# Modulation products on four column strips of TensorE, with a summing turn into columns

**Profiler page.** How to read it: one execution, slowest core, us unless ns; L and a number is a source line. 1 busy time by engine, 2 the same in 40 slices (tenths; PEclk the granted TensorE clock), 3 DMA queues, 4 the chain that set the end, 5 groups by cost and what they waited for, 6 DMA issues and landing times. The chain is left out here.

```text
span 4588.7 us, 48174 instructions
## 1 busy us (share of the span) xinstructions
PE 4028.7 (88%) x19788; PEld 3183.8 (69%) x19788; DVE 1634.9 (36%) x2793; ACT 1369.6 (30%) x2081; POOL 1284.9 (28%) x496
## 2 busy tenths in 40 slices
PE   7998799989987999799878876999977988777997
PEld 5855588868566888576766655888865667755886
DVE  3322433233224232344545544111133555443112
ACT  3334333233433232323322223121122333333222
POOL 3303344433033443110212212222222013223443
PEclk9999899999998999886898987999998888888998
DMA  3122222221222222200111230111212010101222
GB/s 108 57 77 89 74 97 96 84 82 56 86 85 73 98 92 92 71 19 5 47 51 51 83 101 28 65 60 60 65 37 71 14 33 28 33 28 60 90 95 68
DMA packets 309519, 299.09 MB, mean 65 GB/s; under 512 B 5627, under 2 KB 306741, under 8 KB 308789
## 3 DMA queue, kind: packets, MB, share of 16 engines
q1 hardware_dynamic: 307392, 295.06, 19.7%
q10 hardware_dynamic: 1908, 0.95, 0.1%
HBM read 293.89 MB, written 2.10 MB: 65 GB/s over the span
## 5 line engine op out<-in xcount | busy, mean ns | idle before, releaser
L481 POOL TENSOR_TENSOR w_lo<-w_raw,w_hi 128x2048 fp32r<-128x2048 f32 (+3 forms) x260 | 1020.7, 3926 | 2833.6 <-ACT w_hi L184 2414.7
L530 PE MATMUL bank<-b_h,w_hi 128*128 128x512 f32 (+1 forms) x1664 | 621.2, 373 | 30.7 <-DVE b_h L1830 27.2
L531 PE MATMUL bank<-b_h,w_hi 128*128 128x512 f32 (+1 forms) x1664 | 605.6, 364 | 0.0
L532 PE MATMUL bank<-b_h,w_lo 128*128 128x512 f32 (+1 forms) x1664 | 602.9, 362 | 0.0
L184 ACT ACTIVATE w_hi<-w_raw 128x2048 fp32r<-128x2048 f32 (+3 forms) x260 | 427.2, 1643 | 555.6 <-PE bank L532 473.0
L530 PE MATMUL bank<-a_h,w_hi 128*128 128x512 f32 x1216 | 499.9, 411 | 63.5 <-issue 26.6
L532 PE MATMUL bank<-a_h,w_lo 128*128 128x512 f32 x1216 | 490.6, 403 | 0.0
L531 PE MATMUL bank<-a_h,w_hi 128*128 128x512 f32 x1216 | 488.3, 402 | 0.0
L530 PEld LDWEIGHTS bank<-b_h,w_hi 128*128 128x128 f32 x1664 | 325.6, 196 | 103.0 <-issue 35.3
L531 PEld LDWEIGHTS bank<-b_h,w_hi 128*128 128x128 f32 x1664 | 325.5, 196 | 52.2 <-issue 3.3
L532 PEld LDWEIGHTS bank<-b_h,w_lo 128*128 128x128 f32 x1664 | 325.4, 196 | 52.3
(11 more groups left out here) (311 smaller groups left out, 6767.6 us busy)
## 6 DMA issues: line engine op xcount, KB each, us to landing
w_raw<-w_in SPq DMA_DIRECT2D x48, 1024.0 KB, 5.1
w_raw<-w_mod SPq DMA_DIRECT2D x48, 1024.0 KB, 5.1
w_raw<-w_up SPq DMA_DIRECT2D x44, 1024.0 KB, 5.0
w_raw<-w_ffn_in SPq DMA_DIRECT2D x40, 1024.0 KB, 5.0
w_raw<-w_in SPq DMA_DIRECT2D x40, 512.0 KB, 3.6
w_raw<-w_down SPq DMA_DIRECT2D x16, 1024.0 KB, 5.0
w_raw<-w_ffn_out SPq DMA_DIRECT2D x16, 768.0 KB, 4.4
w_raw<-w_ffn_out SPq DMA_DIRECT2D x16, 640.0 KB, 4.0
```

The source lines that it names most:

```text
L481: pool.engine.tensor_tensor(k.wlo[slab.split % 2][:, flat], k.raw[slab.n % 2][:, flat], k.whi[slab.split % 2][:, flat].bitcast(F32), ALU.s ...
L530: nc.tensor.matmul(out, w_hi, x_hi, start=first, stop=False)
L531: nc.tensor.matmul(out, w_hi, x_lo, start=False, stop=False)
L532: return nc.tensor.matmul(out, w_lo, x_hi, start=False, stop=last)
```

**Starting point.**

| what | value |
|---|---|
| median of three runs | 4586.36 us |
| profiled execution, its own time | 4589.98 us |
| its span | 4588.7 us |
| TensorE matmul busy | 4028.7 us (88%) |
| TensorE weight load busy (overlaps matmul) | 3183.8 us (69%) |
| VectorE busy | 1634.9 us (36%) |
| ScalarE busy | 1369.6 us (30%) |
| GpSimd busy | 1284.9 us (28%) |
| mean granted TensorE clock | 0.915 |

**Reference program.**

```python
def modulation(cond, w, b):
    return jnp.split(jax.nn.silu(cond) @ w + b, N_MOD, axis=-1)
...
        ml = modulation(c[:, None, :], w_mod[l], b_mod[l])
        mc = modulation(c_ctx[None, None, :], w_mod[l], b_mod[l])
        g = norm_g[l]
        hl = adaln(xl, g[0], ml[0], ml[1])
        hc = adaln(xc, g[0], mc[0], mc[1])
```

**Modification.** The conditions are widened from 2 to 32 columns, the other 30 zero, and cleared once in the set-up. The eight matmuls of a slab go in turn to four strips of 32 columns of the array, and so to four strips of 32 rows of the bank: strip `kk % 4` takes slices `kk` and `kk + 4`. The copy takes all 128 rows of the bank instead of two. In place of the two transposes, two matmuls take the copied 128 x 128 halves as weights and a 128 x 2 constant with ones in every 32nd row, which adds the four strips and turns them into columns at once. The load of that constant is one more at the start, and the turn waits for it.

```diff
--- before.py
+++ after.py
@@ -82,6 +82,7 @@
     c = {}
     c["c_ident"] = np.eye(P, dtype=np.float32)
     c["c_ones"] = np.ones((P, P), np.float32)
+    c["c_quarters"] = (j[:, None] % 32 == np.arange(2)[None, :]).astype(np.float32)
     c["c_pair"] = (j[:, None] // HD == j[None, :] // HD).astype(np.float32)
     c["c_dist0"], c["c_dist1"], c["c_dist2"] = distances(0), distances(1), distances(2)
     before = j[None, :] < j[:, None]
@@ -323,7 +324,8 @@
     k.dist = [small(k, "dist0_c", [2 * P]), small(k, "dist1_c", [P]), small(k, "dist2_c", [P])]
     k.causal, k.causal_neg = small(k, "causal_c", [P]), small(k, "causal_neg_c", [P])
     k.zeros, k.eps, k.least = small(k, "zeros", [1]), small(k, "eps", [1]), small(k, "least", [1])
-    k.cond, k.cond_sig = small(k, "cond", [DC, 2]), small(k, "cond_sigmoid", [DC, 2])
+    k.cond, k.cond_sig = small(k, "cond", [DC, 32]), small(k, "cond_sigmoid", [DC, 2])
+    k.quarters = small(k, "quarters_c", [2])
     k.mod = [small(k, f"mod{l}", [6 * DC, 2]) for l in range(DEPTH)]
     k.lo_e = small(k, "lb_logits_e", [2, DEPTH, HGH])
     k.lb, k.lb1 = small(k, "lower_bound", [DEPTH, 2, HGH]), small(k, "one_less_bound", [DEPTH, 2, HGH])
@@ -798,7 +800,8 @@
     nc, ins = k.nc, k.ins
     act.engine.dma_start(k.ident[:], ins["c_ident"]).then_inc(k.loads["ident_in"].sem, 16)
     for dst, name in ((k.ones, "c_ones"), (k.pair, "c_pair"), (k.dist[0], "c_dist0"), (k.dist[1], "c_dist1"),
-                      (k.dist[2], "c_dist2"), (k.causal, "c_causal"), (k.causal_neg, "c_causal_neg")):
+                      (k.dist[2], "c_dist2"), (k.causal, "c_causal"), (k.causal_neg, "c_causal_neg"),
+                      (k.quarters, "c_quarters")):
         act.engine.dma_start(dst[:], ins[name]).then_inc(k.loads["masks_in"].sem, 16)
     for row, m, col, n, src in k.vector_loads:
         act.engine.dma_start(st.stage[row:row + m, col:col + n], src).then_inc(k.loads["vectors_in"].sem, 16)
@@ -1656,6 +1659,8 @@
     on, act, v = k.on["setup_dve"], k.on["setup_act"], k.nc.vector
     for sem, value in reached(k, k.vectors_ready):
         dve.wait_ge(sem, value)
+    v.memset(k.cond[:], 0.0).then_inc(on.sem, on.mark(dve, "no cond"))
+    dve.wait_ge(on.sem, on.at("no cond"))
     for j, name in enumerate(("c", "c_ctx")):
         dve.wait_ge(act.sem, act.at(f"cond{j}"))
         v.tensor_tensor(k.cond[:, :, j], k.cond_sig[:, :, j], k.vec(name, 0, DC), ALU.mult).then_inc(
@@ -1738,8 +1743,9 @@
         pe.wait_ge(sem, value)
     pe.wait_ge(k.drained[use.bank].sem, use.before)
     for kk in range(DC):
-        done = k.nc.tensor.matmul(k.bank[use.bank][0:2, 0:SLAB_F], k.cond[:, kk, :], slab.raw[:, kk, :],
-                                  start=kk == 0, stop=kk == DC - 1)
+        at = 32 * (kk % 4)
+        done = k.nc.tensor.matmul(k.bank[use.bank][at:at + 32, 0:SLAB_F], k.cond[:, kk, :], slab.raw[:, kk, :],
+                                  start=kk < 4, stop=kk >= 4, tile_position=(0, at))
     done.then_inc(k.full[use.bank].sem, k.full[use.bank].mark(pe, use.full))
 
 
@@ -1748,17 +1754,18 @@
     dve.wait_ge(k.full[use.bank].sem, use.full)
     for sem, value in reached(k, st.after):
         dve.wait_ge(sem, value)
-    k.nc.vector.tensor_copy(st.row[0:2, :], k.bank[use.bank][0:2, 0:SLAB_F]).then_inc(
+    k.nc.vector.tensor_copy(st.row[:, :], k.bank[use.bank][:, 0:SLAB_F]).then_inc(
         k.drained[use.bank].sem, k.drained[use.bank].mark(dve, use.empty))
 
 
 def tensor_mod_columns(k, pe, st):
     use, copied = st.use, st.copied
     pe.wait_ge(k.drained[copied.bank].sem, copied.empty)
+    pe.wait_ge(k.loads["masks_in"].sem, k.masks_loaded)
     pe.wait_ge(k.drained[use.bank].sem, use.before)
     for j in range(2):
-        done = k.nc.tensor.transpose(k.bank[use.bank][:, 2 * j:2 * j + 2], st.row[0:2, j * P:(j + 1) * P],
-                                     k.ident[0:2, 0:2])
+        done = k.nc.tensor.matmul(k.bank[use.bank][:, 2 * j:2 * j + 2], st.row[:, j * P:(j + 1) * P], k.quarters[:],
+                                  start=True, stop=True)
     done.then_inc(k.full[use.bank].sem, k.full[use.bank].mark(pe, use.full))
 
 
@@ -3015,7 +3022,7 @@
 
 def order_of_work(k):
     ins = k.ins
-    k.sources, k.mod_at, k.mod_done, k.masks_loaded = slab_sources(ins), 0, [[] for _ in range(DEPTH)], 16 * 7
+    k.sources, k.mod_at, k.mod_done, k.masks_loaded = slab_sources(ins), 0, [[] for _ in range(DEPTH)], 16 * 8
     lay_vectors(k)
     rows = place(k, "x_rows", AT_WORK + 16, [ST, D])
     rows_ctx = place(k, "ctx_rows", AT_WORK + 32, [CT, D])
```

**Outcome.** Faster: a run takes 1.3% less time than it did.

The changed kernel takes 4532.26 us (median of four runs, 4524.47 to 4538.60) against 4588.38 us for the kernel before, measured beside it (median of four): a ratio of 0.9867, with a 95% interval of 0.9832 to 0.9902. That is 56 us less. The profiled execution took 4538.60 us, with a span of 4537.3 us.

A forecast was written before the change was run, and what follows sets the result against it. TensorE works through its list in order, 48 slabs costing it 177.5 us; net savings of 100 us (full overlap) or 53 us (half), about 60% kept, gave 60 or 32 us, weighed to 38 us off 4586: 4548 us, range 4500 to 4607.

The forecast's parts named there:

- half overlap: Modulation slabs: only one strip's second record overlaps the next's first; slab about 2.0 us, 53 us net, 32 us kept; likeliest.
- full overlap: Modulation slabs: all four strips run side by side; slab about 1.0 us, 100 us net in all, 60 us kept.
- The price of the longer turn: Turn into columns after each slab: two short records in 0.28 us become four with full weight loads, about 0.5 us more.
- The share that reaches the end: Gate stages and recurrence: about 60% of TensorE's net saving shortens the kernel, as some turns into waits.
- the forecast's full case: Modulation slabs with all four strips overlapping: 2.1 us net per slab, 100 us in all, 60 us kept.
- two of its reasons: For keeping 60%: third slab's saving becomes a wait in the gate stages; shorter filler lengthens waits for ScalarE in the recurrence.
- the third slab's saving: First two layers: turns into a wait, since the gate slab's load needs the second slab's raw buffer; 12.1 us load and split.
- TensorE's waits for ScalarE: Recurrence: TensorE already waits for ScalarE, and shorter filler lengthens such waits; no separate size given.
- The way to a slower kernel: Modulation slabs: strips don't overlap, longer turn adds 24 us, 4610 us; slower by over 0.5% given 0.16.

**Why the direction was right and the size fell between two cases.**

A modulation slab is here the eight fp32 matmuls that multiply the two conditions with one 1 MB piece of weights; the turn brings its result into columns. These slabs are filler between pieces of attention, in the two gate stages (three slabs after each slab of gate weights), and of the recurrence.

**The main cause.** The change made the kernel 56 us faster (4588.4 to 4532.3 us) because four fp32 matmuls on four column strips run at the same time. A modulation slab of eight matmuls fell from 3.62 to 1.07 us; in one stretch of 0.18 us eight of its records were in flight where two had been. With all eight matmuls put in one strip, its 32 rows copied and turned, and everything else of the change kept, the slab took 3.64 us and the kernel 4595.4 us, as long as before (ratio 1.0005, 0.9988 to 1.0021); with two strips, 1.92 us and 4557.3 us.

**The overlap was judged too low.** The forecast of 38 us less lay between 32 us for half overlap, with the greater weight, and 60 us for full overlap; 56 us were measured. It held it likeliest that a matmul's two records, which use the same strip, would let only neighbouring strips overlap, for a slab of 2.0 us. That step failed. In the first slab of the changed kernel the records started in four waves of four: the first four within 20 ns, the next four about 0.22 us later. The kernel before puts no matmuls on different column strips side by side in the modulation, so its slabs could not have shown it. The Trainium skill, "TensorE: Matmul & The Clock Gate", section "Part 3: Packing small matmuls — row/col tiling", gives 2.38 times for three column tiles. The traces agree in kind: 1.9 times with two strips (3.64 to 1.92 us) and 3.4 times with four (3.62 to 1.07 us), here in fp32.

**The price of the longer turn came out, in part by luck.** Turning a slab's result into columns was put at 0.5 us more, from four full weight loads of 0.196 us in a row. The 48 turns rose from 13.4 to 36.3 us of TensorE, 0.48 us each. But only 0.32 us of that come from the four records with full weight loads (0.28 to 0.60 us, seen with one strip at nearly the old clock); the rest comes from turns that ran at the lower clock, which the forecast did not have.

**The share that reaches the end was about right, its reasons only in part.** By the forecast's full case, 100 us net would come off TensorE and 60% of it off the time; the 60% was a judgement and no sum. Measured, in the profiled executions, 92 us net came off (114.8 us of slabs less 22.9 us of turns), and 50.5 us of the stages' length, 55%; the 56 us between the medians would be 61%. That it came so near is in part luck, because the clock was not in it and two of its reasons did not hold as stated. The missing 41 us are 27.1 us of new idle time and 14.3 us that the other matmuls took longer for the same work.

- In the gate stages the idle time was forecast to come from the gate slab that follows each three slabs, whose load and split depend on the second of them, so that the third slab's saving would be lost whole. With only the third slab of each three on four strips and one strip elsewhere, a gate stage still became 3.9 us shorter, of 10.3 us that its slabs gave back; with only the first two, 11.7 us; with all three, 15.9 us (one execution each). So about two thirds of the third slab's saving turned into a wait, not all. The place was right: the waits in front of the gate slab's matmuls rose from 7.3 to 12.8 us in the first gate stage of that run.
- In the recurrence the shorter filler was forecast to lengthen TensorE's waits for ScalarE. That step failed: the longest of them went from 28.8 to 27.5 us. The 12.8 us of new idle time stand in front of results of GpSimd (12.6 to 17.5 us) and VectorE (the copies 3.7 to 9.0 us, another next to none to 3.7) and of a slab's load (next to none to 3.6), less what shrank elsewhere.
- The wait that looks newest in the changed kernel, the turn for VectorE's copy of the bank (23.6 us in all, 12.5 before), is not what holds the rest. With the copy moved right behind the slab it disappeared from the gate stages, and the kernel took 4529.3 us against 4532.3: in the first gate stage 7.3 us of it went and 5.0 us came back in front of the softmax, the split and the loads. So several chains end close together there once the filler is short.
- The lower clock was not in the forecast. The granted clock of the gate stages fell from 0.94 to 0.87 and that of the recurrence from 0.91 to 0.86, and TensorE was busy at 1.2 GHz for 154 us of the three stages, against 92 before. By the times of the same work at either level that cost it some 26 us (an estimate), of which 11 to 12 us lie in the other matmuls, most of their 14.3, and the rest in the slabs and turns; how much of it reached the end is not shown. Where it struck is plain in one place. These are the gate slab's first matmuls in windows of the changed kernel and of the kernel before (window, length, busy time of each engine, granted clock, DMA share, GB/s):

```profile
274.36:278.34 3.98, 3.98 (x10) 3.11 (x10) 0.00 (x0) 0.00 (x0) 0.00 (x0) 0.50 0.73 248
```

```profile
276.93:279.90 2.97, 2.97 (x12) 2.15 (x12) 0.00 (x0) 0.00 (x0) 0.00 (x0) 1.00 0.65 202
```

In the changed kernel TensorE came to them from a stretch of 4.16 us in which it was busy for 1.12 us, and nine of them ran at 1.2 GHz. The clock had fallen before the turn in that stretch, which took 1.01 us behind 1.89 us of idle time. In the kernel before the same turn stood behind 1.88 us of idle time and took its usual 0.28 us, and the gate slab's matmuls ran at 2.4 GHz; what differs ahead of it is the slab, 3.62 us in place of 1.07. That shorter filler leaves TensorE idle more and at the lower level more is seen in every stage; no run held the clock fixed, so that the idle time is what lowered it was not shown by itself. It is not the amount of idle time alone: with the copy moved right behind the slab the first gate stage had 19.4 us of it instead of 21.8 and a granted clock of 0.84 instead of 0.87, the second 24.7 us instead of 22.5 and 0.88 instead of 0.87 (one execution each).

**The way to a slower kernel did not come about.** It needed strips that do not overlap because they read the same 128 rows; its price was the longer turn alone, 24 us. With one strip, which is that case, the longer turn cost TensorE 16 us and the kernel was not measurably slower than before (by 10 us at most).

**What to carry to other kernels.**

The fp32 matmuls here filled two of the array's 128 columns; spreading their accumulation over four column strips and adding the strips in the matmul that follows cut a slab to 30% of its time, and all slabs together to 35%, since some ran at the lower clock. Price such a gain by what the shorter work stood in for: it was filler between pieces of attention and recurrence, and only 55 to 61% of the net saving reached the end, the rest going to waits that it had covered and to a lower clock. A share of that kind is a guess until the waits are read stage by stage: one that had been named beforehand did not grow, and others did. When a wait shows up behind a change, take it away in a run before calling it the loss; here 7.3 us of it in a stage gave 5.0 us back to the waits behind it.

**What the runs showed that had not been expected.**

- The two records of an fp32 matmul do not stand in the way of strips: with two strips two records started together, with four strips four, and a wave took 0.22 us either way, as one record did before.
- Weight loads for 32 columns took 106 to 110 ns against 80 to 85 ns for two (in the first slab of either kernel), and stayed hidden: a slab of one strip took 3.64 us with 32 columns and 3.62 us with two.
- The same other matmuls cost 14.3 us more in the three stages, where TensorE had less to do between them and the granted clock was lower (0.87 against 0.94, 0.86 against 0.91). Slabs and turns paid as well: a slab took 1.93 us instead of 1.07 where it ran at 1.2 GHz.
